# Root-mean-square norms with one GpSimd operation, a halved last row block, an earlier PSUM copy, and a re-laid small weight

## The diff under test

- Each norm's root becomes one GpSimd operation. `EPS` enters as one more column of the row tile: the tiles are 8 columns wider, column 1024 holds `32 * sqrt(EPS)`, and ScalarE squares 1025 columns with scale 1/32, so that the sum is the mean plus `EPS`. The first root then needs one more small memset on VectorE.
- ScalarE copies row block 6's (and then 7's) transposition out of PSUM one square earlier than before.
- The last row block (15) is squared in halves of 512 columns. The root of the first half's sum is written into column 1025 and enters the second square as one more element. The final scaling and the store are halved as well.
- `pool_w` lies in memory as 128 rows of 2 KB, where it was 512 pieces of 512 bytes.

The order of the DMA transposes on the queue is the same in both kernels.

```diff
+ROOT_D = 32.0
+EPS_X = ROOT_D * EPS ** 0.5
-    pw_d = din("pw", [4, 128, 128]).ap().rearrange("g c d -> c g d")
+    pw_d = din("pw", [128, 4 * 128]).ap()
...
-        xt = [sb(f"xt{i}", [128, D]) for i in range(NXS)]
-        xt_s = sb("xt_s", [128, D])
+        xt_all = sb("xt", [128, NXS + 1, D + 8])
+        xt = [xt_all[:, i, 0:D] for i in range(NXS)]
+        xt_s = xt_all[:, NXS, 0:D]
...
+        def with_eps(gs):
+            return xt_all[0:rows(gs), NXS if gs == 16 else gs % NXS, 0:D + 1]
...   (ScalarE)
-                src = xtile(gs)
+                act.wait_ge(d_init.sem, d_init.n("eps"))
-                t.activation(out=junk[0:m, :], in_=src[0:m, :], func=AF.Square,
+                t.activation(out=junk[0:m, 0:D + 1], in_=with_eps(gs), func=AF.Square, scale=1.0 / ROOT_D,
                              accum_out=dst[0:m, gs:gs + 1]).then_inc(a_sq.up((kind, gs)), 1)
+            def square_last():
+                act.wait_ge(d_th.sem, d_th.n((15, 0)))
+                act.wait_ge(a_sq.sem, a_sq.n(("h half", 15)) - 1)
+                t.activation(out=junk[:, 0:512], in_=xt[7][:, 0:512], func=AF.Square,
+                             accum_out=ssh[:, 17:18]).then_inc(a_sq.up(("h half", 15)), 1)
+                act.wait_ge(d_th.sem, d_th.n((15, 1)))
+                act.wait_ge(p_half.sem, p_half.n(15))
+                act.wait_ge(a_sq.sem, a_sq.n(("h", 15)) - 1)
+                t.activation(out=junk[:, 0:514], in_=xt_all[:, 7, 512:D + 2], func=AF.Square, scale=1.0 / ROOT_D,
+                             accum_out=ssh[:, 15:16]).then_inc(a_sq.up(("h", 15)), 1)
...
             square("h", 0)
+            evacuate(6)
             square("h", 1)
-            evacuate(6)
+            evacuate(7)
             square("h", 2)
-            evacuate(7)
             square("h", 3)
...
-                for s in range(4):
+                for s in range(4 if b < 3 else 3):
                     square("h", 4 * b + s)
+            square_last()
...   (VectorE)
+            def out_norm_last():
+                dve.wait_ge(p_rh.sem, p_rh.n(15))
+                dve.wait_ge(a_sq.sem, a_sq.n(("h", 15)))
+                for h in range(2):
+                    cs = slice(h * 512, (h + 1) * 512)
+                    t.scalar_tensor_tensor(out=xt[7][:, cs], in0=xt[7][:, cs], scalar=rh[:, 15:16], in1=fgb[:, cs],
+                                           op0=ALU.mult, op1=ALU.mult).then_inc(d_ty.up((15, h)), 1)
...
+            t.memset(xt_all[:, :, D:D + 1], EPS_X).then_inc(d_init.up("eps"), 1)
...
-                out_norm(4 * b + 3)
+                if b < 3:
+                    out_norm(4 * b + 3)
+            out_norm_last()
...   (GpSimd)
-                t.tensor_scalar(out=dst[0:m, gs:gs + 1], in0=src[0:m, gs:gs + 1], scalar1=1.0 / D, scalar2=EPS,
-                                op0=ALU.mult, op1=ALU.add).then_inc(p_own.up(), 1)
-                pool.wait_ge(p_own.sem, p_own.n)
-                t.tensor_tensor(out=dst[0:m, gs:gs + 1], in0=dst[0:m, gs:gs + 1], in1=neghalf[0:m, :],
+                t.tensor_tensor(out=dst[0:m, gs:gs + 1], in0=src[0:m, gs:gs + 1], in1=neghalf[0:m, :],
                                 op=ALU.pow).then_inc(done.up(gs), 1)
...
-            t.dma_start(out=pw[:], in_=pw_d).then_inc(m_pw, 16)
+            t.dma_start(out=pw[:].rearrange("p g d -> p (g d)"), in_=pw_d).then_inc(m_pw, 16)
...
-                for s in range(4):
+                for s in range(4 if b < 3 else 3):
                     rstd("h", 4 * b + s)
+            pool.wait_ge(a_sq.sem, a_sq.n(("h half", 15)))
+            t.tensor_tensor(out=xt_all[:, 7, D + 1:D + 2], in0=ssh[:, 17:18], in1=half[:],
+                            op=ALU.pow).then_inc(p_half.up(15), 1)
+            rstd("h", 15)
...   (DMA queue)
-            for gs in range(12, 16):
+            for gs in range(12, 15):
                 store_y(gs)
+            for h in range(2):
+                sp.wait_ge(d_ty.sem, d_ty.n((15, h)))
+                t.dma_start(out=yp[15 * 128:16 * 128, h * 512:(h + 1) * 512],
+                            in_=xt[7][:, h * 512:(h + 1) * 512]).then_inc(m_y[7], 16)
```

More of the change, by code:

```diff
@@ L137, in build_program @@
         neghalf = sb("neghalf", [128, 1])
+        half = sb("half", [128, 1])
         ones = sb("ones_row", [1, 128])
         tmpfix = sb("tmpfix", [128, 16])
-        xt = [sb(f"xt{i}", [128, D]) for i in range(NXS)]
-        xt_s = sb("xt_s", [128, D])
+        xt_all = sb("xt", [128, NXS + 1, D + 8])
+        xt = [xt_all[:, i, 0:D] for i in range(NXS)]
+        xt_s = xt_all[:, NXS, 0:D]
         xsb = [sb(f"xsb{i}", [128, D], BF16) for i in range(2)]
@@ L147, in build_program @@
         rx = sb("rx", [128, NSUB])
-        ssh = sb("ssh", [128, NSUB])
+        ssh = sb("ssh", [128, NSUB + 1])
         rh = sb("rh", [128, NSUB])
@@ L164, in build_program @@
         mix_s = sb("mix_s", [128, NKC, 64], BF16)
-        junk = sb("junk", [128, D], BF16)
+        junk = sb("junk", [128, D + 8], BF16)
         pT = ps("pT", [128, 1024], BF16)
@@ L244, in build_program @@
         SQ += [("x", gs) for gs in range(8, 12)] + [("h", gs) for gs in range(4, 8)]
-        SQ += [("x", gs) for gs in range(12, 16)] + [("h", gs) for gs in range(8, 16)]
+        SQ += [("x", gs) for gs in range(12, 16)] + [("h", gs) for gs in range(8, 15)] + [("h half", 15), ("h", 15)]
         pe_g = Count(sem("pe_g"), range(2))
@@ L257, in build_program @@
         a_t1 = Count(sem("a_t1"), BJ)
-        d_init = Count(sem("d_init"), ["zeros", "halo"])
+        d_init = Count(sem("d_init"), ["zeros", "eps", "halo"])
         d_sc = Count(sem("d_sc"), ["in"])
@@ L270, in build_program @@
         d_th = Count(sem("d_th"), ALL_UNITS)
-        d_ty = Count(sem("d_ty"), OUTS)
+        d_ty = Count(sem("d_ty"), OUTS[:-1] + [(15, 0), (15, 1)])
         d_own = Steps(sem("d_own"))
-        p_id = Count(sem("p_id"), ["neghalf", "ones", "bf"])
+        p_id = Count(sem("p_id"), ["neghalf", "half", "ones", "bf"])
         p_rx = Count(sem("p_rx"), SUBS)
@@ L277, in build_program @@
         p_rh = Count(sem("p_rh"), OUTS)
+        p_half = Count(sem("p_half"), [15])
         p_own = Steps(sem("p_own"))
@@ L883, in _ @@
             t.memset(neghalf[:], -0.5).then_inc(p_id.up("neghalf"), 1)
+            t.memset(half[:], 0.5).then_inc(p_id.up("half"), 1)
             t.memset(ones[:], 1.0).then_inc(p_id.up("ones"), 1)
@@ L888, in _ @@
                             pattern=[[-1, 128]], channel_multiplier=1).then_inc(p_id.up("bf"), 1)
-            pool.wait_ge(p_id.sem, p_id.n("neghalf"))
+            pool.wait_ge(p_id.sem, p_id.n("half"))
             rstd("x", 0)
@@ L1001, in _ @@
             for k in range(NXS):
-                sp.wait_ge(m_y[k], 16 * 2)
+                sp.wait_ge(m_y[k], 16 * (3 if k == 7 else 2))
             t.nop()
@@ L1028 @@
     psc = np.ascontiguousarray(np.asarray(pool_scale, f)[0].reshape(4, 128).T)
-    pw = np.ascontiguousarray(np.asarray(pool_w, f)[0])
+    pw = np.ascontiguousarray(np.asarray(pool_w, f)[0].transpose(1, 0, 2).reshape(128, 4 * 128))
     if "nc" not in _NC_CACHE:
```

## What the kernel has to compute

```python
def _rmsnorm(x, g):
    r = lax.rsqrt(jnp.mean(x * x, axis=-1, keepdims=True) + EPS)      # EPS = 1e-6
    return (x * r) * g

proj = h @ w_in                                 # h = _rmsnorm(x, norm_g); 1024 -> 3072
b_g, c_g, u, z_a, v, z_b = split(proj)          # 512 columns each
cu  = c_g * u
y_a = b_g * conv3(cu, conv_w) * silu(z_a)       # causal, 3 taps
pooled = window_mean(v, 2 / 4 / 8 / 16) - v     # 4 groups of 128 channels, causal
y_b = (pooled @ pool_w[group]) * pool_scale * silu(z_b)
out = _rmsnorm(x + concat(y_a, y_b) @ w_out, final_g)
```

## The kernel as it stood

| | us |
|---|---|
| time, median of 3 runs | 269.17 |
| the profiled execution, its own time | 267.94 |
| its span, on the slowest core (8 cores: 264.9 to 266.4) | 266.4 |
| TensorE busy (94% of the span) | 251.3 |
| VectorE busy (62%) | 164.2 |
| ScalarE busy (36%) | 96.7 |
| GpSimd busy (35%) | 93.9 |
| a 512 KB store of output rows, median from issue to landing | 2.7 |
| share of the DMA engines, 19.0 to 44.6 us of the span | 1.04 |
| share of the DMA engines, 90 to 258 us | 0.26 |

### One profiled run, no edit

One profiled execution on the slowest core, in us unless ns is written; L12 is line 12 of the kernel. 1 busy time (PEld: TensorE's weight loads), 2 busy tenths in 40 slices (PEclk: granted clock), 3 DMA queues, 4 the chain that ended last, 5 costly groups with the idle time before them and its releaser, 6 DMA issues.

```text
span 266.4 us, 4385 instructions; the slowest of 8 cores (264.9 to 266.4 us)
## 1 busy us (share of the span) xinstructions
PE 251.3 (94%) x1348; PEld 116.2 (44%) x1348; DVE 164.2 (62%) x271; ACT 96.7 (36%) x179; POOL 93.9 (35%) x139
## 2 busy tenths in 40 slices
PE   6869998999998999999999999999999999999980
PEld 2234554555444444444444444444444444444430
DVE  1662576566895734788867527888766327656473
ACT  2553332344244736143213452442134332222231
POOL 1579875002113398611012588110023980000121
PEclk9999999999999999999999999999999999999996
DMA  5999999999900886122202870222213200000033
GB/s 125 251 201 163 170 166 202 205 204 209 204 26 0 316 265 176 35 46 41 39 0 118 271 241 6 39 42 43 39 76 142 104 0 0 0 0 3 1 157 157
DMA packets 18424, 29.88 MB, mean 112 GB/s; under 512 B 11361, under 2 KB 12513, under 8 KB 17634
## 3 DMA queue, kind: packets, MB, share of 16 engines
q1 hardware_dynamic: 16146, 21.09, 26.4%
q0 software_dynamic: 2256, 8.52, 19.2%
HBM read 26.78 MB, written 9.24 MB: 135 GB/s over the span
## 4 chain that ended last, share of the span: by engine, by line
PE 78%; DMA 13%; DVE 2%; issue 2%; ACT 1%; POOL 1%; SPq 1%; POOLq 0%; ACTq 0%; DVEq 0%
PE pP L400 56%; PE pO L441 11%; PE pP L441 10%; DMA w_in_bf<-w_in 9%; DMA xt<-xp 4%; PE pW L410 1%; ACT junk L527 1%; PE pT L373 1%; DVE xt L752 1%; DVE xsb L666 0%; DVE xt L759 0%; SPq L936 0%; POOL rx L850 0%; ACT hT L540 0%; DVE xsb L676 0%
## 5 line engine op out<-in xcount | busy, mean ns | idle before, releaser
L400 PE MATMUL pP<-hT,w_in_bf 128*128 128x512 bf16 x768 | 171.8, 379 | 1.7 <-DMA w_in_bf<-w_in 1.0
L400 PEld LDWEIGHTS pP<-hT,w_in_bf 128*128 128x128 bf16 x768 | 73.8, 98 | 88.0 <-issue 2.3
L527 ACT ACTIVATE junk<-xt 128x1024 bf16<-128x1024 f32 x32 | 33.8, 1056 | 49.6 <-DVE xt L752 42.0
L847 POOL TENSOR_SCALAR rh<-ssh 128x1 f32<-128x1 f32 (+1 forms) x17 | 4.2, 245 | 98.4 <-ACT junk L527 98.4
L593 ACT ACTIVATE A<-cu_ext,consts_sb 128x512 f32<-128x512 f32 x16 | 11.6, 724 | 52.2 <-DVE cu_ext L721 49.8
L441 PE MATMUL pP<-w_out_bf,mix 128*128 128x512 bf16 x128 | 29.3, 379 | 0.0
L441 PE MATMUL pO<-w_out_bf,mix 128*128 128x512 bf16 x128 | 29.2, 379 | 0.0
L759 DVE SCALAR_TENSOR_TENSOR xt<-xt,rh,fgb 128x1024 f32<-128x1024 f32 x16 | 21.8, 1360 | 5.9 <-POOL rh L850 5.9
L880 POOL TENSOR_TENSOR s2buf<-v_ext 128x526 f32<-128x526 f32 (+3 forms) x16 | 22.9, 1433 | 1.7
L847 POOL TENSOR_SCALAR rx<-ssx 128x1 f32<-128x1 f32 (+1 forms) x17 | 3.9, 227 | 55.6 <-ACT junk L527 55.3
L732 DVE SCALAR_TENSOR_TENSOR A<-cu_ext,consts_sb,A 128x512 f32<-128x512 f32 x16 | 12.0, 752 | 14.9 <-ACT A L593 14.9
(11 more groups left out here) (87 smaller groups left out, 213.2 us busy)
## 6 DMA issues: line engine op xcount, KB each, us to landing
xt<-xp SPq DMA_DIRECT2D x16, 512.0 KB, 6.6
yp<-xt SPq DMA_DIRECT2D x16, 512.0 KB, 2.7
w_in_bf<-w_in POOLq DMA_DIRECT2D x4, 1024.0 KB, 27.3
w_out_bf<-w_out POOLq DMA_DIRECT2D x2, 1024.0 KB, 34.5
w_in_bf<-w_in POOLq DMA_DIRECT2D x4, 256.0 KB, 7.6
w_in_bf<-w_in POOLq DMA_DIRECT2D x2, 512.0 KB, 10.3
fgb<-fg SPq DMA_DIRECT2D x1, 512.0 KB, 29.5
v_ext_s<-sp SPq DMA_DIRECT2D x1, 480.0 KB, 15.1
```

Source lines behind the costliest of these rows:

```text
L400: ins = t.matmul(bank[:, 0:n], lhsT=w_in[:, off + kc * width:off + kc * width + 128], rhs=hT_of(b)[:, kc, 0:n], start=(kc == 0), stop=(kc ...
L527: t.activation(out=junk[0:m, :], in_=src[0:m, :], func=AF.Square, accum_out=dst[0:m, gs:gs + 1]).then_inc(a_sq.up((kind, gs)), 1)
```

## Measured

The kernel now needs 1.3% less time.

The changed kernel took 266.0 us (median of 4 runs, 264.28 to 267.7) against 269.17 us; the ratio is 0.9869 with a 95% interval of 0.9834 to 0.9903. By the ratio the gain is 1.3%, or 3.5 us of 269.17 (2.6 to 4.5), where 2.4 us were forecast; the two medians alone differ by 3.2 us. The span of the slowest core fell from 266.4 to 262.8 us.

What follows compares the result with a forecast made beforehand. TensorE was taken as gapless at full clock from 90 to 258 us, leaving start, middle and end: 0.4 + 0.98 + 1.0 = 2.4 us, so 269.17 becomes 266.8 us, range 265.8 to 268.3.

Steps and rivals of the forecast that it cites:

- the small weight on the queue: Start: 512 short packets become 128 long ones ahead of the awaited weight piece; estimated gain 0.4 us, priced by no row.
- An earlier start alone gains nothing: Start: first projection starts some 0.35 us earlier, but that only lengthens TensorE's 0.99 us wait for weights at 44.7 us.
- The moved copy: Middle: with ScalarE's copy ahead of the 1.06 us square, the second transposition's wait goes; 0.98 us reach the end whole.
- The end: After the last residual: square less 0.45, root less 0.34, halved scaling adds 0.1, store perhaps 0.3 less; about 1.0 us.
- Wider row tiles: Rival: loads and stores at 4128-byte pitch move slower, full DMA stretch before 44.6 us grows some 3 us; ends at 269.8.

## Afterwards

### Why the prediction fell short

The forecast was a gain of 2.4 us (to 266.8 us, in a range of 265.8 to 268.3). The ratio of 0.9869 makes it 3.5 us, to 265.6, which is 0.2 us below the range; the median of the runs, 266.0, lies inside it, so the miss is a narrow one. The mechanisms were the right ones, and one term was sized too small.

- **The failed step: the small weight on the queue, priced at 0.4 us.** The forecast said that an earlier start only lengthens the wait for weights, that only the `pool_w` in fewer, longer pieces ahead of the weight piece could shift that, and guessed 0.4 us, "since no row prices it". In the two profiles the start gained 1.21 us (median over the cores: the first transposition between the output projections at 71.81 us before, 70.60 us after), 0.91 of it behind the start of the first projection. The main cause is `pool_w`: its layout alone, put into the kernel before, made it 1.6 us faster on a second chip, where that took 270.38 us (ratio 0.9941, interval 0.9913 to 0.9969). The time from weight piece 6 to piece 7 fell from 10.32 to 8.57 us in the whole change, and TensorE's waits for DMA from 1.11 to 0.21 us. The term is thus some 0.9 us by the two profiles and 1.6 by the time on the second chip. There the kernels with 512 pieces waited longer for DMA (medians of 2.25 and 2.61 us), so the layout may have had more to give; the kernel before was not traced there. On three of the eight cores TensorE waited for `pool_w` itself before the change, which the forecast, with the slowest core's rows alone, did not see.
- **A row did bound it.** TensorE's wait of 0.99 us for the piece, with the 0.35 us by which it would come earlier, says how much the queue could give back on that core: up to 1.34 us. On the slowest cores of the two executions 1.25 us came back. A term without a price should have taken this room as its range, 0 to 1.34, and the range of the whole forecast should have reached 0.9 us further down.
- **Why short pieces cost.** The layout changes no bytes, and the DMA engines were full (a share of 1.04 from 19.0 to 44.6 us). In the packet records of core 3 512 packets of 256 written bytes took 54 ns each on average and 128 of 1024 took 101 ns, so that the same data held 16 engines for 1.73 us before and 0.81 us after. With 1024 pieces of half that size the changed kernel took 271.56 us, slower than the kernel before (ratio 1.0044, interval 1.0019 to 1.0068; a fall of TensorE's clock on five cores has a part in that), and the time between the two weight pieces grew to 14.16 us. The Trainium skill (DMA: Bandwidth & Descriptors, section Specifications) gives 512 B as the smallest transfer that keeps full rate. Counted by written bytes the trace agrees, with 4.7 bytes a nanosecond at 256 B (256 / 54) and 10.1 at 1024 B (1024 / 101); counted by bytes read the slow pieces are 512 B long, and no run here shows which count matters.
- **An earlier start alone gains nothing: not contradicted.** With the one-operation roots alone the kernel took 270.08 us against 270.38 (ratio 0.999, interval 0.9966 to 1.0013), and 0.35 us were saved at its end, so no gain of the start is left that could be measured. Its TensorE waited 2.61 us for DMA, against 0.27 in the kernel with the layout alone on the same chip, and by the first transposition it was 1.59 us behind that. That the shorter roots move the start of the first projection is not shown: its medians, 0.34 us apart in the two profiles, lie within the spread of the cores, and with the same roots and the old layout it started at 18.32 us, no earlier than the 18.27 with the layout alone.
- **The moved copy, forecast 0.98 us: right, and 0.2 more.** The wait of the second transposition went, and block 0's output projections took 1.16 us less. It shows on every core: from the first transposition to block 1 all three traced kernels with the copy in its old place took 17.25 to 17.31 us, and all three with it moved took 16.10 to 16.18, on both chips. The 0.98 us are the idle time; the rest is the overlap that a stall loses. The chain of waits (start, us, what) has these two rows before the change:

```profile
86.01 0.61 PE pT L373 x8
86.62 3.57 PE pO L441 x16
```

  and these after it:

```profile
83.78 0.45 PE pT L382 x8
84.22 3.57 PE pO L450 x16
```

  The eight transposes take 0.61 us in both. In the unbroken run they start at 83.61 us by the timeline, 0.17 before the matmuls ahead of them end, and so hold the chain for only 0.45.
- **The end, forecast 1.0 us: right on the first chip.** From the last matmul to the end 7.67 us became 6.69. On the second chip the changed kernel took 7.10 with the old layout and 6.81 with 1024 pieces, against 7.66 with the layout alone, so there it gave 0.6 to 0.9. With the roots alone this stretch was 7.31 us against 7.66 in the kernel with the layout alone, so 0.35 are the root; the rest goes with the halved square, scaling and store, which were not run alone. The store of half a row block landed in 2.1 us where a whole one took 2.7 before.
- **Wider row tiles, the rival that would have made it slower by some 3 us: not seen.** Rows 4128 bytes apart did not slow the kernel with the roots alone (270.08 us against 270.38). The row loads landed in 6.0 to 6.7 us (medians of four kernels) with wide tiles, and in 6.1 and 6.6 with narrow ones.

The parts fit the whole no better than their noise allows: 1.6 us for the layout alone, 0.3 for the roots alone, 1.16 for the moved copy and 0.63 for the rest of the end (0.98 less 0.35) make 3.7 us, against 3.5 measured. The last two come from the traces and were not run alone, and the intervals of the first two are some 0.7 us to either side. Put together another way, the change without the layout gained 2.5 us and the layout alone 1.6, which makes 4.1.

### What to carry to other kernels

Where the first wait for a load stands in a stretch of full DMA engines, look at everything ahead of it on the same queue: a small weight counts by its pieces and not by its bytes alone, and one contiguous row for each partition was the cheapest of the three layouts here. Work made faster ahead of such a wait gained nothing measurable here while the queue was as long as before. And when a term has no price, the wait that it can shorten bounds it; look at that wait on every core, and carry the bound into the range.

### What the hardware showed that was not expected

A small load sets more than its share of DMA time: 256 KB in 1024 pieces needed 2.04 us of 16 engines, only 0.31 more than in 512, but the following weight piece landed about 3.5 us later (14.16 against 10.68 us behind the piece before), and `pool_w` itself kept TensorE waiting on all eight cores. The wait that this made had a second price. With 1024 pieces TensorE of core 3 idled 4.49 us, to 42.29 us of the span. The granted clock fell within that wait, and TensorE worked on at 0.50, the lower level (1.2 GHz), until it came back to 1.00 (2.4 GHz) between 47 and 48 us. Stretches of that kernel (span, busy us of PE, PEld, DVE, ACT, POOL, granted clock, DMA share, GB/s):

```profile
43.00:44.00 1.00, 1.00 (x4) 0.35 (x3) 0.75 (x1) 0.00 (x0) 0.00 (x0) 0.50 1.08 180
46.00:47.00 1.00, 1.00 (x11) 0.64 (x10) 0.54 (x1) 0.00 (x0) 0.00 (x0) 0.50 0.98 201
47.00:48.00 1.00, 1.00 (x5) 0.36 (x4) 0.29 (x2) 0.69 (x2) 0.00 (x0) 0.64 1.01 188
48.00:50.00 2.00, 2.00 (x18) 1.06 (x17) 1.50 (x2) 0.98 (x4) 0.00 (x0) 1.00 1.00 225
```

The length of the wait alone does not tell whether the clock falls: core 7 waited 2.81 us and then showed 0.50 from 41 to 44 us, core 5 waited 3.46 us and stayed at 1.00. The changed kernel does not idle there, and the same time shows 1.00:

```profile
40.00:45.00 5.00, 5.00 (x39) 2.52 (x38) 3.30 (x7) 1.67 (x4) 2.85 (x6) 1.00 0.99 200
45.00:50.00 5.00, 5.00 (x46) 2.63 (x45) 3.14 (x10) 2.10 (x5) 0.00 (x0) 1.00 1.03 211
```

Five microseconds at half the clock are about 2.5 us of TensorE's work on core 3, a little over half of what the wait itself cost.
